# Six weight subtractions of the last S5 batches, on GpSimd in place of VectorE

## The edit

Loads 46 to 51 leave `DVE_LOADS`. In batches 10 to 15 VectorE skips them, and the loop in `split_weights` of GpSimd, which runs over all loads in order and passes over those in `DVE_LOADS`, makes their low parts with the same subtraction. TensorE waits for GpSimd's semaphore for these six. Loads 29 to 45, 52 and 53 remain with VectorE.

```diff
-    DVE_LOADS = [0, 1, *VALUE_LOADS, *range(S5_LOAD + 1, S5_END + 2)]
+    DVE_LOADS = [0, 1, *VALUE_LOADS, *range(S5_LOAD + 1, LOWS[GA + 2].start), *range(LOWS[-1].stop, S5_END + 2)]
...
                 for n in LOWS[b]:
-                    low_weights(n)
+                    if n in DVE_LOADS:
+                        low_weights(n)
```

## The computation

```python
def _s5_mixer(h, w_in, ..., w_glu, b_glu, w_out):
    u, z = jnp.split(h @ w_in, [D_INNER], axis=-1)          # D_INNER = 2048
    # 128 groups of 16 channels, each with 64 complex states
    lam_bar = jnp.exp(lam * dt)
    b_bar = ((lam_bar - 1.0) / lam)[..., None] * b_cplx
    bu = einsum('blgi,gpi->blgp', u32, b_bar)
    _, states = lax.associative_scan(combine, (a, bu), axis=1)
    y = Re(states) @ c_re - Im(states) @ c_im + d_skip * u32
    y = jax.nn.gelu(y)
    y = y * jax.nn.sigmoid(y @ w_glu + b_glu)               # w_glu: 2048 x 2048
    y = y * jax.nn.silu(z)
    return y @ w_out
```

## The kernel as it stood

| what | us |
|---|---|
| median of 3 runs (lowest, highest) | 1663.3 (1660.11, 1663.89) |
| profiled execution, its own time / span | 1658.89 / 1657.1 |
| TensorE matmul busy in the span | 1611.1 (97%) |
| VectorE busy | 991.1 (60%) |
| ScalarE busy | 725.5 (44%) |
| GpSimd busy | 473.8 (29%) |
| VectorE, `ring_lo` (L2154), 31 times | 70.4, mean 2285 ns, lowest 2279, highest 2293 ns |
| GpSimd, `ring_lo` (L2891), 90 times | 394.6, mean 4385 ns |
| seven of the VectorE ones, batches 9 to 15 | at 650.6 to 750.6 in the span |

### Its profile

The page is one execution under the profiler, slowest core; times in us unless marked ns, Lnnn a source line. Parts: engine busy times, 40 slices in busy tenths (PEclk is TensorE's granted clock), DMA queues, the critical chain, the costliest instruction groups (busy, mean ns, idle before and its releaser), DMA issues.

```text
span 1657.1 us, 24669 instructions
## 1 busy us (share of the span) xinstructions
PE 1611.1 (97%) x10008; PEld 1283.1 (77%) x10008; DVE 991.1 (60%) x1485; ACT 725.5 (44%) x1128; POOL 473.8 (29%) x169
## 2 busy tenths in 40 slices
PE   9999999999999998999999999998999999999998
PEld 7778688887778876778888886775778888888887
DVE  4356635776999989984573656978874222222123
ACT  4482433334565577665433333336763322222122
POOL 2221124343000000000344432234773344334332
PEclk9999999999999999999999999999999999999999
DMA  5232012334655554546734332322003323332332
GB/s 178 77 102 77 27 52 77 101 102 138 154 144 127 149 148 115 122 125 215 235 117 137 102 100 59 103 63 85 2 8 95 102 78 101 102 85 80 95 88 86
DMA packets 271382, 172.01 MB, mean 104 GB/s; under 512 B 91931, under 2 KB 249974, under 8 KB 271142
## 3 DMA queue, kind: packets, MB, share of 16 engines
q1 hardware_dynamic: 259664, 150.49, 32.8%
q10 hardware_dynamic: 11158, 18.08, 3.2%
q0 software_dynamic: 448, 1.88, 0.3%
HBM read 144.87 MB, written 16.78 MB: 98 GB/s over the span
## 4 chain that ended last, share of the span: by engine, by line
PE 80%; DVE 9%; ACT 4%; SPq 3%; issue 1%; DMA 1%; ACTq 0%; POOL 0%; DVEq 0%; POOLq 0%
PE PS L745 23%; PE PS L746 22%; PE PS L747 22%; SPq L2956 1%; PE PS L1357 1%; PE PA L974 1%; DVE ring_lo L2154 1%; PE PS L1345 1%; SPq L2946 1%; PE PA L998 1%; PE PA L1307 1%; PE PA L1002 1%; PE PA L1097 1%; SPq L2968 1%; PE PA L1099 1%
## 5 line engine op out<-in xcount | busy, mean ns | idle before, releaser
L2891 POOL TENSOR_TENSOR ring_lo<-ring,ring_hi 128x2048 fp32r<-128x2048 f32 (+2 forms) x90 | 394.6, 4385 | 1094.8 <-ACT ring_hi L1507 1092.2
L1507 ACT ACTIVATE ring_hi<-ring 128x2048 fp32r<-128x2048 f32 (+2 forms) x121 | 221.0, 1828 | 205.7 <-PE PS L747 167.6
L746 PE MATMUL PS<-U3l,ring_hi 128*128 128x512 f32 x352 | 139.9, 397 | 0.0
L745 PE MATMUL PS<-U3h,ring_hi 128*128 128x512 f32 x352 | 139.4, 396 | 0.0
L747 PE MATMUL PS<-U3h,ring_lo 128*128 128x512 f32 x352 | 138.9, 395 | 0.0
L2834 DVE TENSOR_TENSOR SF<-PS,rs 128x512 f32<-128x512 f32 x22 | 15.2, 691 | 162.7 <-PE PS L747 162.7
L745 PE MATMUL PS<-HT5h,ring_hi 128*128 128x512 f32 x256 | 105.5, 412 | 0.0
L747 PE MATMUL PS<-HT5h,ring_lo 128*128 128x512 f32 x256 | 101.4, 396 | 0.0
L746 PE MATMUL PS<-HT5l,ring_hi 128*128 128x512 f32 x256 | 101.2, 395 | 0.0
L2055 ACT ACTIVATE SF<-SF 128x512 f32<-128x512 f32 x22 | 13.9, 631 | 170.9 <-DVE SF L2834 170.9
L2154 DVE TENSOR_TENSOR ring_lo<-ring,ring_hi 128x2048 fp32r<-128x2048 f32 x31 | 70.4, 2285 | 18.8 <-ACT ring_hi L1507 18.6
(11 more groups left out here) (501 smaller groups left out, 4057.3 us busy)
## 6 DMA issues: line engine op xcount, KB each, us to landing
ring<-in_gla_w_in SPq DMA_DIRECT2D x20, 1024.0 KB, 5.2
ring<-in_s_w_in SPq DMA_DIRECT2D x16, 1024.0 KB, 6.0
ring<-in_s_w_glu SPq DMA_DIRECT2D x16, 1024.0 KB, 5.7
ring<-in_w_gate SPq DMA_DIRECT2D x22, 512.0 KB, 4.0
ring<-in_w_up SPq DMA_DIRECT2D x22, 512.0 KB, 5.3
ring<-in_w_down SPq DMA_DIRECT2D x16, 704.0 KB, 4.6
ring<-in_w_in SPq DMA_DIRECT2D x9, 1024.0 KB, 5.8
ring<-in_gla_w_out SPq DMA_DIRECT2D x8, 1024.0 KB, 5.7
```

The costliest lines, as they stand in the source:

```text
L745: pe.matmul(dst, w[0], x[0], start=start, stop=False)
L746: pe.matmul(dst, w[0], x[1], start=False, stop=False)
L1507: act.activation(ring_hi[:, n % NSLOT, 0:plan.size[n]], ring[:, n % NSLOT, 0:plan.size[n]], ACT.Copy)\
L2891: pool.tensor_tensor(ring_lo[:, n % NSLOT, at], ring[:, n % NSLOT, at], ring_hi[:, n % NSLOT, at].bitcast(F32), ALU.subtract).then_inc(wlo ...
```

## Timing with the edit

The kernel now needs 0.9% more time.

| | before | after |
|---|---|---|
| median, us (lowest to highest) | 1662.82 (1660.11 to 1663.89), 4 runs | 1676.35 (1674.24 to 1678.27), 4 runs |
| ratio to before, 95% interval | | 1.009 [1.0075, 1.0105] |
| span of the profiled execution | 1657.1 | 1673.2 |
| GpSimd `ring_lo`, times, busy us, mean ns | 90, 394.6, 4385 | 96, 422.7, 4403 |
| VectorE `ring_lo`, times, busy us | 31, 70.4 | 25, 56.7 |

The kernel is slower by 13.5 us; the two profiled executions (1658.89 and 1675.0 us) are 16.1 us apart. The last line of the table is the odd one: six subtractions of 2.28 us, 13.7 us in all, have left VectorE, and it is busy for 7.1 us more.

The account below looks back on a forecast made before the run. Nearly full TensorE (17.36 of 18.00 us) and its loop with ScalarE were taken as the bound. Between 0.4 + 0 and 0.4 + 1.4 = 1.8 us is given back, say 1.5 of 1663.3: 1661.8 us, range 1657.8 to 1664.8.

Parts of the forecast that it names:

- I take no contention: VectorE's own weight subtraction: 2279 to 2293 ns wherever it ran, so no slowing by GpSimd was assumed.
- the slower side: Batches 10 to 15: GpSimd traffic stretches VectorE's remaining 15.8 us; a fifth needed for 1669 us; chance of slower 0.09.
- Reading the chain of waits alone: VectorE's chain, S5 batches 10 to 15: 2.2 us for each of about five batches, 11 us; not expected.
- TensorE and ScalarE hold each other at nearly the same period: Steady batches: ScalarE's WB copy holds TensorE's transpose; their loop keeps a period close to 18 us without VectorE.
- the 0.64 that was given as the most: Steady batch: TensorE busy 17.36 of 18.00 us, so no batch can shorten by more than about 0.64 us.
- weights made on GpSimd come early enough: Loads 46 to 51: each weight is prepared two batches before use, 36 us, so slower GpSimd costs nothing.
- GpSimd's duration: GpSimd's weight subtraction: mean 4.385 us against 2.285, said to cost nothing.

## Review

### Why the prediction was wrong

The forecast was 1661.8 us with a range of 1657.8 to 1664.8, no measurable change; the kernel took 1676.35.

**The main cause.** A VectorE instruction with both operands in SBUF that meets a GpSimd instruction already reading SBUF doesn't proceed until GpSimd's is done. Each of the six moved subtractions (4.56 to 4.59 us on GpSimd) starts while VectorE scans the states and holds one instruction of the scan: one took 3.11 us in place of 0.69, five took 5.00 to 5.02 in place of 0.70. That is 2.4 + 5 x 4.3 = 24 us of holding, on an engine that had no idle time from the scan of batch 10 to that of batch 14, for six subtractions of 2.28 us taken away. With GpSimd's six instructions turned into writes without a read, at the same place and with the same semaphores, nothing was stretched and the kernel took 1658.56 us against 1660.42 before (ratio 0.9985 [0.9975, 0.9994]). With all six subtractions left on VectorE and only idle reading work added on GpSimd, it took 1680.77.

The Trainium skill, "SBUF — State Buffer", section "Who interferes with whom", states this rule: a VectorE instruction with two SBUF inputs contends with a GpSimd instruction that reads SBUF, not with one that only writes it. The traces agree with it: held 4.30 us beside a subtraction and 1.58 beside a copy, not at all beside a write; and a pair of VectorE products that read one operand from PSUM ran its usual 1.41 us inside GpSimd's 4.56.

**The step that failed: "I take no contention".** The prediction took it from VectorE's own weight subtraction, whose 31 instances before the change all lay within 2279 to 2293 ns. That showed only that none of these 31 had run beside a GpSimd instruction that reads SBUF. With GpSimd's idle reading added beside it, the same subtraction took 3340 ns once. The trace before did hold the answer, in other lines. VectorE's powers of the state factors, before the change:

```profile
324.27 0.69 DVE L2406 TENSOR_TENSOR XT<-XT,PS 128x512 f32<-128x512 f32 x1
324.88 4.51 DVE L2378 TENSOR_TENSOR ctmp<-PW,PT 128x256 f32<-128x256 f32 x1
329.42 0.43 DVE L2379 TENSOR_TENSOR ctmp<-PW,PT 128x256 f32<-128x256 f32 x1
```

and GpSimd at that time, before the change:

```profile
324.48 4.63 POOL L2891 TENSOR_TENSOR ring_lo<-ring,ring_hi 128x2048 fp32r<-128x2048 f32 x1 [10.42 <-ACT ring_hi L1507]
```

A 128x256 product took 4.51 us where its neighbour took 0.43, and it ended with GpSimd's subtraction. It is not alone: outside the batches that were changed, some 40 VectorE instructions of the trace before took over 0.3 us longer than the shortest of their tiles and shape, each beside a GpSimd weight subtraction, by about 100 us in all. Whoever compares an instruction with its equals, where GpSimd is active, finds them.

**The price put on the slower side.** It was named as a stretch spread over VectorE's batch, a tenth of 15.8 us, with 1 us net per batch needed for 1669 us. The hold is not a share of VectorE's time but the rest of one GpSimd instruction, 4.3 us per batch; less the 2.2 given back that is 2.1 net. The scans of two steady batches lay 20.07 us apart after the change and 17.97 before, and 17.97 - 2.20 + 4.30 = 20.07.

**How 2.1 per batch became 13.5.** The two profiled executions are 16.1 us apart, and VectorE's scans show where. Between the starts of the scans of batches 10 and 14 the change costs 6.55 us (78.42 against 71.87). From scan 14 to 15 it costs 5.70 (20.21 against 14.51): VectorE has no factors left to make there and waits for ScalarE, 6.01 us in place of 2.40, so that the subtraction taken away gives nothing back. What it waits for follows TensorE's output products of batch 14. They began 11.46 us after the start of the scan in place of 7.17, which is the hold in full, and the next group began 3.32 us after them in place of 1.89. TensorE after the change:

```profile
745.28 0.48 PE L1097 MATMUL PA<-KM,UB 128*64 128x64 f32 x4 [2.93 <-issue]
...
748.60 1.12 PE L1085 MATMUL PA<-UB,WB 128*64 128x64 f32 x32
```

and before:

```profile
736.24 0.34 PE L1097 MATMUL PA<-KM,UB 128*64 128x64 f32 x4 [0.84 <-DMA KM<-GS]
...
738.13 1.13 PE L1085 MATMUL PA<-UB,WB 128*64 128x64 f32 x32
```

The granted clock makes the difference: after the change it was 0.50 from 746 to 747 us (the third number from the end of the next row), which is 1.2 GHz, the lower of its two levels. TensorE had been idle for 2.93 us just before these products. Before the change it was 1.00 at this place.

```profile
746.00:747.00 1.00, 1.00 (x24) 1.00 (x22) 0.00 (x0) 0.00 (x0) 0.00 (x0) 0.50 0.06 16
```

Scan 15 itself takes 4.32 us more (11.39 against 7.07). That is 16.6 us on VectorE. Counted on TensorE over the whole span, 10.4 of the 16.1 us are idle time (its waits for the state, in front of the output products, are 11.2 us longer, 15.8 against 4.6), and 5.7 are longer busy time (1616.8 against 1611.1) at a lower mean clock, 0.993 against 0.997. The lower clock goes with the long holds: in the eight executions of the two kernels that hold VectorE for about 4 us a batch (the changed one and the one with idle reading added) it was 0.987 to 0.993, in the 39 of the three others 0.992 to 0.997. What makes it fall no run took apart.

**What held.** Reading the chain of waits alone would have promised 11 us for the relief of VectorE, and the prediction said 1.5 instead, because TensorE and ScalarE hold each other at nearly the same period. With VectorE relieved and not held (GpSimd writing zeros for the six loads) the kernel gained 1.9 us and a batch took 17.27 us, while VectorE waited for ScalarE's rotations. The batch shortened by 0.70 us, a little more than the 0.64 that was given as the most. It also held that weights made on GpSimd come early enough: TensorE's waits for them were 2.1 and 1.7 us over the whole span, as before. GpSimd's duration, 4.4 us against 2.3, was the right number in the wrong place: it cost nothing as a delay of the weights, and 4.3 us per batch as a hold on VectorE.

### What to carry to other kernels

Work that moves from VectorE to GpSimd still takes VectorE's time if it reads SBUF and meets instructions there with both operands in SBUF: price it at GpSimd's duration, not at zero, unless VectorE reads PSUM or is idle beside it. Before such a move, compare the longest instance of VectorE's small two-operand instructions with the shortest of the same shape, in stretches where GpSimd already works; one at ten times the shortest is the sign. The median can hide it: of the seven 128x256 products on the line shown above, the shortest took 0.43 us and the median 4.51. And a chain through an engine that is always busy gives only an upper bound for relieving it, when a second loop has nearly the same period.

### What the runs showed of the hardware that was not expected

- The hold is exclusive and per instruction. Beside one subtraction of 4.58 us a single VectorE instruction took 5.00 in place of 0.70; beside four short ones in a row, four VectorE instructions were held for 0.94 to 1.04 us each, and the four together took 6.26 us on GpSimd, where one subtraction of about the same size took 4.58.
- It depends on reading. GpSimd writing 128x2048 floats in 1.82 us held nothing; reading them once, in 1.90 us, held one instruction for 1.58.
- It can go the other way. In the kernel after the change, GpSimd's subtraction at 963.81 us began beside VectorE instructions with two operands in SBUF that ran back to back; there GpSimd's took 5.69 us in place of about 4.6, and VectorE's last one 0.80, the same one that took up to 5.12 when it was the one held. What decides between the two is not shown.

```profile
963.81 5.69 POOL L2892 TENSOR_TENSOR ring_lo<-ring,ring_hi 128x2048 fp32r<-128x2048 f32 x1 [6.35 <-ACT ring_hi L1507]
```

```profile
963.62 0.74 DVE L2595 TENSOR_TENSOR ssq<-ssq,sq 128x512 f32<-128x512 f32 x1
964.22 0.80 DVE L2581 SCALAR_TENSOR_TENSOR U2lf<-XT,g,U2hf 128x512 fp32r<-128x512 f32 x1
```

- The hold counts as busy time. VectorE was busy for 7.1 us more after 13.7 us of work had left it (24 us of holding less 13.7 would be 10; later in the program it was held some 3.7 us less than before, mostly in the place just shown), and TensorE's wait behind it was put down to "issue", so neither the busy shares nor the list of waits names GpSimd; the instructions in order of time do.
